# One encoder layer on one core: another order of SyncE's loads and stores in the mix and gate phases, and two embedding buffers instead of four

## The chip, the cores and the metric

The program runs on 1 core of one Trainium2 chip. A core has five engines that run their own instruction streams: PE (TensorE, matrix products and transposes), DVE (VectorE), ACT (ScalarE), POOL (GpSimd) and SP (SyncE, which here does nothing but issue DMA transfers). They wait for each other by semaphores. The metric is the device time of one execution in microseconds (us). Most executions of one kernel agree within 0.3%.

## The reference, cut to what matters

```
SEQ = 2048; D_MODEL = 1024; D_FF = 4096; D_PLE = 256; DEPTH = 1
hn = rms_norm(h, g_mix)
qd, kd, vd, qg, kg, vg = split(hn @ w_in)
od = diff_attention(rope(qd), rope(kd), vd, lam, g_subln)        # 4 heads
og = dilated_attention(rope(qg), rope(kg), vg)                   # 8 heads, 3 patterns, mixed by their
                                                                 # softmax denominators
h = h + concat(od, og) @ w_out
hn = rms_norm(h, g_mlp)
h = h + square(relu(hn @ w_up)) @ w_down
gate = sigmoid(rms_norm(h, g_ple) @ w_ple_gate)
h = h + gate * (p @ w_ple_proj)                                  # p: (2048, 256) embeddings
return rms_norm(h, g_final)
```

Everything is float32. The kernel splits each float32 operand into a high and a low part and makes each product from three matmuls (`matmul3`).

## The kernel before, in words

The 2048 tokens are 16 tiles of 128. Six phases follow each other: `project`, `differ` (differential attention), `dilated`, `Mix`, `Mlp` and `Gate`. Each phase has a program for each engine, and each engine runs its programs one after the other, strictly in the order in which they are written; nothing reorders them. The change touches SP's program in `Mix` and in `Gate`.

**Mix** (names begin with `d_`). For each tile t, SP loads `nd` (three unnormalised outputs of the dilated patterns, three transfers of 256 KB) and `md` (their maxima and sums, 24 KB) into one of two slots; `od` (the output of group A) into the left half of `mixed[t % 2]`; and `x` into `h[t % 4]`. DVE's `merge(t)` (L1507 to L1526) weighs `nd` by the sums, and POOL's `merge(t)` (L1598, L1602) adds the three parts into the right half of `mixed`, and increments `merged`. PE turns both halves (`turn`, L1619), ACT and DVE split them into high and low, and PE's `products(t)` makes `mixed @ w_out` in 48 matmuls. DVE's `residual(t)` (L1536) adds them to x in `h`; PE turns h one tile later (`turn_h`, L1355), DVE writes the turned tile times a gain to `xt` (`h_out`, L1556). SP stores h and xt to memory, and eight times loads an xt tile again for the MLP (`load_xt`).

PE's order in iteration t is: turn tile t+1, products of tile t, turn h of tile t-1. DVE's is: low parts of tile t+1, `merge(t + 2)`, `residual(t)`, `h_out(t - 1)`. SP's waits in Mix: `load_nd(t)` waits for POOL's merge of tile t-2 (its slot), `load_od(t)` for PE's turn of tile t-2, `load_x(t)` for the store of h of tile t-4 and for its turn, `store_h(t)` for the residual, `store_xt(t)` for `h_out(t)`.

**Gate** (names begin with `f_`). For each tile, PE turns h (`f_turned`, 8 transposes, L2079) and the embeddings (`f_e_turned`, 2 transposes, L2086), then makes `h @ w_ple_gate` (48 matmuls, `gate_acc`) and `p @ w_ple_proj` (12 matmuls, `emb_acc`). PE's loop turns tile t+1 and then makes the products of tile t. Behind the products of tile t come ACT's sigmoid, DVE's product with the gate (`gated`, L2184), POOL's sum (L2225), ACT's square (L2155), DVE's mean, POOL's root and DVE's `out` (L2197). SP loads h into `h[t % 4]` and the embeddings into `emb[t % 4]`, and stores `out`. `load_early` (in the MLP's program) loads h and embeddings of tiles 0 and 1, `load_rest` h of tiles 2 and 3.

Of the kernel before, what the change touches and what calls it, by code (L numbers as in the profile page):

```python
# [21 lines left out]
P = 128  # L22
SEQ = 2048
DM = 1024
TILES = SEQ // P
# [6 lines left out]
D_PLE = 256  # L32
# [16 lines left out]
class Kit:  # L49


    def __init__(self, nc, dram):
        self.nc, self.dram, self.sems = nc, dram, []
# [27 lines left out]
def place(kit, name, kb, shape, dt=F32):  # L81
    return Places(kit.nc, "", FIXED + int(kb * KB))(name, shape, dt)
# [5 lines left out]
class Fixed:  # L88
# [18 lines left out]
    def small(self, name, shape):  # L107
        t = self.sb(name, shape)
        assert self.sb.next <= FIXED
        return t  # L110
# [36 lines left out]
def project_phase(kit, block, fixed):  # L147
# [16 lines left out]
    with ExitStack() as mem:  # L164
# [86 lines left out]
        if True:  # L251
# [229 lines left out]
            def _(pe):  # L481
# [41 lines left out]

                pe.wait_ge(const_in, 32)
                turn(0)
                for n in range(NV):
                    for t in range(TILES):
                        if n == 0 and t + 1 < TILES:
                            turn(t + 1)
                        values(n, t)  # L530
# [753 lines left out]
class Mix:  # L1284
# [100 lines left out]
    def program(self, block, dilated, mlp):  # L1385
        nc, D, S, fixed = self.nc, self.D, self.S, self.fixed
        h, nd, md, mixed = self.h, self.nd, self.md, self.mixed
        NP, H, G = len(PATTERNS), MAPS, 2
        LATER = 8

        @block.sync
        def _(sp):
            def load_nd(t):
                if t >= 2:
                    sp.wait_ge(S["merged"], t - 1)
                for k in range(NP):
                    sp.dma_start(nd[t % 2][:, k * H:(k + 1) * H], D["nd"][k, t * P:(t + 1) * P]).then_inc(self.nd_in[t % 2], 16)
                sp.dma_start(md[t % 2][:].rearrange("p k h c -> p k (h c)"), D["md"][:, t * P:(t + 1) * P].rearrange(
                    "k p h c -> p k (h c)")).then_inc(self.nd_in[t % 2], 16)

            def load_x(t):
                if t >= 4:
                    sp.wait_ge(self.h_stored[t % 4], 16 * (t // 4))
                    self.wait_turned(sp, t - 4)
                sp.dma_start(h[t % 4][:], D["x"][t * P:(t + 1) * P]).then_inc(self.x_in[t % 4], 16)

            def store_h(t):
                sp.wait_ge(S["h"], 2 * t + 2)
                sp.dma_start(D["h"][t * P:(t + 1) * P], h[t % 4][:]).then_inc(self.h_stored[t % 4], 16)

            dilated.wait_stored(sp)
            load_nd(0)
            load_nd(1)
            load_x(0)
            load_x(1)
            self.load_gains(sp)
            load_nd(2)
            for t in range(TILES):
                if t + 3 < TILES:
                    load_nd(t + 3)  # L1420
                if t + 2 < TILES:
                    self.load_od(sp, t + 2)
                    load_x(t + 2)
                if t == TILES - 2:
                    self.wait_merged(sp)
                    mlp.load_up(sp, 0)
                if t:
                    store_h(t - 1)
                if t >= 2:
                    self.store_xt(sp, t - 2)  # L1430
                if 4 <= t < 4 + LATER:
                    self.wait_xt(sp, t - 4)
                    mlp.load_xt(sp, 0, t - 4)
            store_h(TILES - 1)
            self.store_xt(sp, TILES - 2)

        @block.scalar
        def _(act):
# [512 lines left out]
class Gate:  # L1951


    def __init__(self, kit, fixed, mlp):
        self.nc, self.D, self.fixed, self.mlp = kit.nc, kit.dram, fixed, mlp
        G, PC = 2, D_PLE // P
        self.w_hi = place(kit, "f_w_hi", 0, [P, KC, DM], F32R)
        self.w_lo = place(kit, "f_w_lo", 32, [P, KC, DM], F32R)
        self.raw = place(kit, "f_raw", 136.25, [P, KC // 2, DM])
        self.raw_b = place(kit, "f_raw_b", 48, [P, KC // 2, DM])  # L1960
        self.e_raw = place(kit, "f_e_raw", 96, [P, PC, DM])
        self.e_hi = place(kit, "f_e_hi", 80, [P, PC, DM], F32R)
        self.e_lo = place(kit, "f_e_lo", 96, [P, PC, DM], F32R)
        self.h = [place(kit, f"f_h{k}", kb, [P, DM]) for k, kb in enumerate((64, 76, 68, 72))]
        self.emb = [place(kit, f"f_emb{k}", kb, [P, D_PLE]) for k, kb in enumerate((152.25, 153.25, 134.25, 135.25))]
        self.xt_hi = [place(kit, f"f_xt_hi{k}", kb, [P, KC, P], F32R) for k, kb in enumerate((88, 104))]
        self.xt_lo = [place(kit, f"f_xt_lo{k}", kb, [P, KC, P], F32R) for k, kb in enumerate((92, 108))]
        self.et_hi = [place(kit, f"f_et_hi{k}", kb, [P, PC, P], F32R) for k, kb in enumerate((154.25, 132.25))]
        self.et_lo = [place(kit, f"f_et_lo{k}", kb, [P, PC, P], F32R) for k, kb in enumerate((155.25, 133.25))]
        self.gate = place(kit, "f_gate", 112, [P, G, GROUP])  # L1970
        self.gated = place(kit, "f_gated", 116, [P, G, GROUP])
        self.junk = place(kit, "f_junk", 120, [P, DM])
        self.out = [place(kit, f"f_out{k}", 124.25 + 4 * k, [P, DM]) for k in range(2)]
        self.gain_final = place(kit, "f_gain_final", 196.5, [P, DM])
        small = lambda n: fixed.small("f" + n, [P, 2])
        self.ssq, self.mean, self.rstd, self.ssq2, self.mean2, self.rstd2 = (
            small(n) for n in "ssq mean rstd ssq2 mean2 rstd2".split())
        with ExitStack() as mem:
            ps = lambda name, shape: mem.enter_context(kit.nc.psum_tensor("f_" + name, shape, F32))
            self.turned = ps("turned", [P, 2, 4 * P])  # L1980
            self.e_turned = ps("e_turned", [P, 4 * P])
            self.gate_acc = ps("gate_acc", [P, G, GROUP])
            self.emb_acc = ps("emb_acc", [P, G, GROUP])
        self.h_in = [kit.sem(f"f_h_in{k}") for k in range(4)]
        self.emb_in = [kit.sem(f"f_emb_in{k}") for k in range(4)]
        self.stored, self.w_in = (kit.sem_pair("f_" + s) for s in ("stored", "w_in"))
        self.gain_in, self.e_in = kit.sem("f_gain_in"), kit.sem("f_e_in")
        names = ("wa_hi wa_lo wb_scaled wb_hi wb_lo e_whi e_wlo ssq mean rstd turn hi lo e_turn e_hi e_lo gate_acc emb_acc gate gated "
                 "h3 ssq2 mean2 rstd2 out")
        self.S = {name: kit.sem("f_" + name) for name in names.split()}  # L1990
# [2 lines left out]
        sp.dma_start(self.h[t % 4][:], self.D["h2"][t * P:(t + 1) * P]).then_inc(self.h_in[t % 4], 16)  # L1993

    def load_emb(self, sp, t):
        if t >= 4:
            sp.wait_ge(self.S["e_turn"], t - 3)
        sp.dma_start(self.emb[t % 4][:], self.D["p"][t * P:(t + 1) * P]).then_inc(self.emb_in[t % 4], 16)

    def load_early(self, sp):  # L2000
        half = TILES // 2
# [68 lines left out]
    def turn(self, pe, t):  # L2070
        nc, S = self.nc, self.S
        pe.wait_ge(self.h_in[t % 4], 16 * (t // 4 + 1))
        for b in range(2):
            if t:
                pe.wait_ge(S["lo"], 2 * (t - 1) + b + 1)
            else:
                self.mlp.wait_squares(pe)
            for c in range(4):
                ins = nc.tensor.transpose(self.turned[:, b, c * P:(c + 1) * P],  # L2079
                                          self.h[t % 4][:, (4 * b + c) * P:(4 * b + c + 1) * P], self.fixed.ident[:])  # L2080
            ins.then_inc(S["turn"], 1)
        pe.wait_ge(self.emb_in[t % 4], 16 * (t // 4 + 1))
        if t:
            pe.wait_ge(S["e_lo"], t)
        for c in range(D_PLE // P):
            ins = nc.tensor.transpose(self.e_turned[:, c * P:(c + 1) * P], self.emb[t % 4][:, c * P:(c + 1) * P],  # L2086
                                      self.fixed.ident[:])
        ins.then_inc(S["e_turn"], 1)

    def program(self, block):  # L2090
        nc, D, S, fixed, mlp = self.nc, self.D, self.S, self.fixed, self.mlp
        G, PC = 2, D_PLE // P

        @block.sync
        def _(sp):
            for t in range(TILES // 2, TILES):
                mlp.wait_stored(sp, t)
            self.load_emb(sp, 2)
            self.load_emb(sp, 3)
            for t in range(TILES):  # L2100
                sp.wait_ge(S["out"], t + 1)
                if t + 4 < TILES:
                    self.load_h(sp, t + 4)
                    self.load_emb(sp, t + 4)
                sp.dma_start(D["out"][t * P:(t + 1) * P], self.out[t % 2][:]).then_inc(self.stored[t % 2], 16)
            for s in range(2):
                sp.wait_ge(self.stored[s], 16 * TILES // 2)
# [248 lines left out]
```

## Time and profile before

| | |
|---|---|
| Median of 3 runs | 3374.41 us (3371.46 to 3374.82) |
| The profiled execution's own time | 3371.46 us |
| Its span (first to last instruction) | 3369.4 us |
| PE busy | 3288.0 us, 98% |
| DVE / ACT / POOL busy | 49% / 37% / 25% |
| Mean granted TensorE clock | 0.993 |
| Moved by DMA | 316.46 MB, mean 94 GB/s |

An engine's share says how long it was busy, not whether it was waited for: the chain of waits tells that, and for a stretch the timeline of each engine. A time in brackets at the end of a timeline row is how long the engine had been idle before it, and what ended that. The issue of a DMA on SP (SPq) is not the transfer: how long a transfer took from issue to landing stands in the DMA view. Matmuls overlap: 389 ns is the length of one from start to modelled end, while they start about 227 ns apart.

### The profile page before, as it was taken

The numbers are of one execution on the slowest core, as the hardware profiler recorded it, in microseconds if no ns is written. First come the engines' busy times: TensorE is split into PE (matmuls) and PEld (weight loads), VectorE is DVE, ScalarE is ACT, GpSimd is POOL, SyncE is SP. The second block draws the span as 40 slices with busy tenths as digits, with TensorE's granted clock in tenths as the row PEclk, the third lists the DMA queues.
The fourth block names the chain that finished last, engine by engine and source line by source line (L and its number), as shares of the span: only waits on it lengthen the run. The fifth ranks groups of instructions, "written<-read, shape, count | busy, mean of one in ns | idle before, by whom it ended". The sixth has DMA issues, their size and how long they took to land.

```text
span 3369.4 us, 49728 instructions
## 1 busy us (share of the span) xinstructions
PE 3288.0 (98%) x18272; PEld 2833.2 (84%) x18272; DVE 1650.3 (49%) x3005; ACT 1239.7 (37%) x2269; POOL 846.4 (25%) x767
## 2 busy tenths in 40 slices
PE   8999999999999999998999999999999999999998
PEld 8988888888888899996888888888888888888887
DVE  5133344888888856655643333333533333333332
ACT  4011112777777777861222222211211112122432
POOL 2133330111111166742222222212122222222322
PEclk9999999999999999998999999999999999999999
DMA  5233337003032258746851111111521111112221
GB/s 178 80 113 115 125 125 181 26 27 83 20 83 54 61 115 204 181 121 200 255 211 50 50 40 47 50 50 50 185 80 50 49 38 49 50 50 81 91 85 54
DMA packets 248803, 316.46 MB, mean 94 GB/s; under 512 B 74416, under 2 KB 187440, under 8 KB 243376
## 3 DMA queue, kind: packets, MB, share of 16 engines
q1 hardware_dynamic: 245280, 307.82, 30.5%
q10 hardware_dynamic: 3344, 6.29, 0.7%
q8 instruction: 108, 1.77, 0.2%
q14 instruction: 71, 0.58, 0.1%
HBM read 221.39 MB, written 92.67 MB: 93 GB/s over the span
## 4 chain that ended last, share of the span: by engine, by line
PE 90%; DVE 5%; issue 1%; POOL 1%; DMA 1%; SPq 1%; ACT 1%; POOLq 0%; DVEq 0%
PE e_up_acc L138 7%; PE e_up_acc L140 7%; PE e_up_acc L139 7%; PE e_down_acc L140 7%; PE e_down_acc L138 7%; PE e_down_acc L139 7%; PE a_acc L140 5%; PE a_acc L139 5%; PE a_acc L138 5%; PE c_pv L846 5%; PE b_pv L986 4%; PE c_turned L835 3%; PE c_scores L827 3%; PE c_scores L828 3%; DVE c_neg_half L743 2%; DVE c_a_row L776 2%
## 5 line engine op out<-in xcount | busy, mean ns | idle before, releaser
L1887 DVE SCALAR_TENSOR_TENSOR e_h<-e_down_acc,g_inv,e_h 128x512 f32<-128x512 f32 x512 | 378.4, 749 | 814.6 <-PE e_down_acc L140 814.3
L138 PE MATMUL e_up_acc<-e_xt_hi,e_up_hi 128*128 128x512 f32 x1024 | 398.7, 389 | 0.0
L138 PE MATMUL e_down_acc<-e_down_hi,e_u_hi 128*128 128x512 f32 x1024 | 398.4, 389 | 0.0
L140 PE MATMUL e_up_acc<-e_xt_hi,e_up_lo 128*128 128x512 f32 x1024 | 398.4, 389 | 0.0
L140 PE MATMUL e_down_acc<-e_down_hi,e_u_lo 128*128 128x512 f32 x1024 | 398.4, 389 | 0.0
L139 PE MATMUL e_up_acc<-e_xt_lo,e_up_hi 128*128 128x512 f32 x1024 | 398.3, 389 | 0.0
L139 PE MATMUL e_down_acc<-e_down_lo,e_u_hi 128*128 128x512 f32 x1024 | 398.3, 389 | 0.0
L1906 POOL TENSOR_TENSOR e_sq<-e_r 128x512 f32<-128x512 f32 x128 | 134.8, 1053 | 1009.4 <-ACT e_r L1856 1009.4
L743 DVE TENSOR_REDUCE c_neg_half<-c_scores 128x1 f32<-128x1024 f32 x256 | 313.1, 1223 | 82.4 <-PE c_scores L828 82.4
L700 ACT ACTIVATE c_e<-c_scores,c_neg_max 128x1024 f32<-128x1024 f32 x256 | 287.1, 1121 | 58.1 <-DVE c_neg_max L750 50.0
L846 PE MATMUL c_pv<-c_v,c_at 128*128 128x128 f32 x2048 | 270.1, 275 | 0.4 <-ACT c_o L714 0.4
L1849 ACT CAST e_down_hi<-e_down_raw 128x2048 fp32r<-128x2048 f32 x32 | 61.2, 1914 | 545.6 <-PE e_down_acc L140 538.5
L846 PEld LDWEIGHTS c_pv<-c_v,c_at 128*128 128x128 f32 x2048 | 248.6, 192 | 0.5 <-ACT c_o L714 0.5
L827 PE MATMUL c_scores<-c_kt_hi,c_qs 128*128 128x512 f32 x512 | 223.6, 437 | 5.7 <-ACT c_e L700 5.4
L138 PEld LDWEIGHTS e_up_acc<-e_xt_hi,e_up_hi 128*128 128x128 f32 x1024 | 192.2, 188 | 40.2 <-DVE e_xt_lo L1759 0.4
L140 PEld LDWEIGHTS e_up_acc<-e_xt_hi,e_up_lo 128*128 128x128 f32 x1024 | 192.2, 188 | 39.9
L140 PEld LDWEIGHTS e_down_acc<-e_down_hi,e_u_lo 128*128 128x128 f32 x1024 | 192.2, 188 | 39.9
L139 PEld LDWEIGHTS e_down_acc<-e_down_lo,e_u_hi 128*128 128x128 f32 x1024 | 192.2, 188 | 39.9
L139 PEld LDWEIGHTS e_up_acc<-e_xt_lo,e_up_hi 128*128 128x128 f32 x1024 | 192.2, 188 | 39.8
L138 PEld LDWEIGHTS e_down_acc<-e_down_hi,e_u_hi 128*128 128x128 f32 x1024 | 192.2, 188 | 39.8
L1856 ACT ACTIVATE e_r<-e_up_acc 128x512 f32<-128x512 f32 x128 | 76.6, 599 | 389.6 <-PE e_up_acc L140 389.6
L828 PE MATMUL c_scores<-c_kt_lo,c_qs 128*128 128x512 f32 x512 | 202.6, 396 | 0.0
(168 smaller groups left out, 6674.3 us busy)
## 6 DMA issues: line engine op xcount, KB each, us to landing
s_qkt<-a_hl SPq DMA_DIRECT2D x128, 256.0 KB, 2.8
e_up_raw<-w_up_dram SPq DMA_DIRECT2D x32, 1024.0 KB, 5.3
e_down_raw<-w_down_dram SPq DMA_DIRECT2D x32, 1024.0 KB, 4.9
b_kt<-s_qkt SPq DMA_DIRECT2D x64, 256.0 KB, 9.3
a_w_raw<-w_in_dram SPq DMA_DIRECT2D x24, 512.0 KB, 5.3
d_nd<-s_nd SPq DMA_DIRECT2D x48, 256.0 KB, 3.1
b_qs<-s_qkt SPq DMA_DIRECT2D x32, 256.0 KB, 5.2
s_nd<-b_nout SPq DMA_DIRECT2D x16, 512.0 KB, 4.3
```

Of the source, the lines that this page charges most:

```text
L138: nc.tensor.matmul(out, lhs_hi, rhs_hi, start=first, stop=False)
L139: nc.tensor.matmul(out, lhs_hi, rhs_lo, start=False, stop=False)
L140: return nc.tensor.matmul(out, lhs_lo, rhs_hi, start=False, stop=last)
L700: nc.scalar.activation(e[:, n % 2, m, f * HALF:(f + 1) * HALF], bank(n, u), ACT.Exp, bias=neg_max[:, n % 2, m:m + 1], accum_out=sums[:, n ...
L743: nc.vector.tensor_reduce(neg_half[:, m, f:f + 1], bank(n, u), AX.X, ALU.max, negate=True).then_inc(S["halved"], 1)
L827: nc.tensor.matmul(found, queries, kt_hi[h % 2][:, m, cols], start=True, stop=False)
L828: ins = nc.tensor.matmul(found, queries, kt_lo[h % 2][:, m, cols], start=False, stop=True)
L835: ins = nc.tensor.transpose(turned[:, c * P:(c + 1) * P], a_row[:, n % 2, (4 * g + c) * P:(4 * g + c + 1) * P], ident[:])
L846: ins = nc.tensor.matmul(pv[:, :VD], at[:, s, c], v[h % 2][:, c], start=(c == 0), stop=(c == KT - 1))
L986: ins = nc.tensor.matmul(pv[:, w % 2, s * W1:(s + 1) * W1], et[:, w % 2, s * chunks + c], v[:, BASE[p] + r * CHUNKS[p] + j + c, side:side ...
L1887: nc.vector.scalar_tensor_tensor(out=tile, in0=self.down_acc[:, k % 4], scalar=self.fixed.inv[:, z * HT + t:z * HT + t + 1], in1=tile, op0 ...
L1906: nc.gpsimd.tensor_tensor(self.sq[:, k % 2], self.r[:, k % 2], self.r[:, k % 2], ALU.mult).then_inc(S["sq"], 1)
```

## The change

In `Mix`, SP's loop is written anew. The loads of `nd` and `od` are those of tile t+2 (before: `nd` of t+3, `od` of t+2), the load of x that of tile t+3 (before t+2), and the stores are those of h of tile t and xt of tile t-1 (before t-1 and t-2). The reloads of xt come one iteration earlier. In `Gate`, there are two embedding buffers instead of four (the semaphores and indices go with them), and SP issues, at the beginning of iteration t, the embeddings of tile t+1 and h of tile t+3, ahead of the wait for `out` of tile t and its store; before, h and embeddings of tile t+4 were issued after that wait and ahead of the store.

```diff
             load_nd(0)
             load_nd(1)
-            load_x(0)
-            load_x(1)
+            for t in range(3):
+                load_x(t)
             self.load_gains(sp)
-            load_nd(2)
             for t in range(TILES):
+                if t + 2 < TILES:
+                    load_nd(t + 2)
+                    self.load_od(sp, t + 2)
                 if t + 3 < TILES:
-                    load_nd(t + 3)
-                if t + 2 < TILES:
-                    self.load_od(sp, t + 2)
-                    load_x(t + 2)
+                    load_x(t + 3)
                 if t == TILES - 2:
                     self.wait_merged(sp)
                     mlp.load_up(sp, 0)
+                store_h(t)
                 if t:
-                    store_h(t - 1)
-                if t >= 2:
-                    self.store_xt(sp, t - 2)
-                if 4 <= t < 4 + LATER:
-                    self.wait_xt(sp, t - 4)
-                    mlp.load_xt(sp, 0, t - 4)
-            store_h(TILES - 1)
-            self.store_xt(sp, TILES - 2)
+                    self.store_xt(sp, t - 1)
+                if 3 <= t < 3 + LATER:
+                    self.wait_xt(sp, t - 3)
+                    mlp.load_xt(sp, 0, t - 3)
...
     def load_emb(self, sp, t):
-        if t >= 4:
-            sp.wait_ge(self.S["e_turn"], t - 3)
-        sp.dma_start(self.emb[t % 4][:], self.D["p"][t * P:(t + 1) * P]).then_inc(self.emb_in[t % 4], 16)
+        if t >= 2:
+            sp.wait_ge(self.S["e_turn"], t - 1)
+        sp.dma_start(self.emb[t % 2][:], self.D["p"][t * P:(t + 1) * P]).then_inc(self.emb_in[t % 2], 16)
...
-            self.load_emb(sp, 2)
-            self.load_emb(sp, 3)
             for t in range(TILES):
+                if t and t + 1 < TILES:
+                    self.load_emb(sp, t + 1)
+                if t and t + 3 < TILES:
+                    sp.wait_ge(S["out"], t)
+                    self.load_h(sp, t + 3)
                 sp.wait_ge(S["out"], t + 1)
-                if t + 4 < TILES:
-                    self.load_h(sp, t + 4)
-                    self.load_emb(sp, t + 4)
                 sp.dma_start(D["out"][t * P:(t + 1) * P], self.out[t % 2][:]).then_inc(self.stored[t % 2], 16)
```

SP in Gate, the first tiles, before. `f_emb_...` are the four embedding buffers, numbered 21059 to 21062.

```order
L1993 DMA f_h_21055<-s_h 128x1024
L1998 DMA f_emb_21059<-p_dram 128x256
L2105 DMA out_dram<-f_out_21074 128x1024
L1993 DMA f_h_21056<-s_h 128x1024
L1998 DMA f_emb_21060<-p_dram 128x256
L2105 DMA out_dram<-f_out_21075 128x1024
```

The same place in the changed kernel, with two embedding buffers, 21059 and 21060.

```order
L2100 DMA out_dram<-f_out_21072 128x1024
L1993 DMA f_emb_21059<-p_dram 128x256
L1988 DMA f_h_21055<-s_h 128x1024
L2100 DMA out_dram<-f_out_21073 128x1024
L1993 DMA f_emb_21060<-p_dram 128x256
L1988 DMA f_h_21056<-s_h 128x1024
```

Both begin behind the wait for `out` of tile 0. Before, the first embedding load there is that of tile 4; now it is that of tile 2, behind the store of `out`.

SP in the middle of Mix, before, from the store of an h tile on (`d_nd` 14760 and 14761 are the two slots, `d_h` the four tiles of h, `e_xt_lo` the reload of xt).

```order
L1409 DMA s_h<-d_h_14767 128x1024
L1361 DMA s_xt<-d_xt_14770 128x1024
L1733 DMA e_xt_lo<-s_xt 128x8x128
L1397 DMA d_nd_14760<-s_nd 128x512 x3
L1398 DMA g_md_14775<-s_md 128x3x16
L1338 DMA d_mixed_14774<-s_od 128x512
L1405 DMA d_h_14767<-x_dram 128x1024
```

The same place in the changed kernel.

```order
L1409 DMA s_h<-d_h_14767 128x1024
L1361 DMA s_xt<-d_xt_14770 128x1024
L1729 DMA e_xt_lo<-s_xt 128x8x128
L1397 DMA d_nd_14760<-s_nd 128x512 x3
L1398 DMA g_md_14775<-s_md 128x3x16
L1338 DMA d_mixed_14773<-s_od 128x512
L1405 DMA d_h_14767<-x_dram 128x1024
```

The kinds of transfers follow each other in the same order. What has changed is the tile of each: behind the store of h of tile 5 there stood `nd` of tile 10 and now stands `nd` of tile 8; `od` goes into the other half of `mixed`.

## Rows read from the trace of the kernel before

**Rows 1.** The page: its head, PE's busy time, the chain that ended last

```profile
span 3369.4 us, 49728 instructions
...
PE 3288.0 (98%) x18272; PEld 2833.2 (84%) x18272; DVE 1650.3 (49%) x3005; ACT 1239.7 (37%) x2269; POOL 846.4 (25%) x767
...
PE 90%; DVE 5%; issue 1%; POOL 1%; DMA 1%; SPq 1%; ACT 1%; POOLq 0%; DVEq 0%
```

**Rows 2.** Busy time by stretch; last: granted clock, DMA share, GB/s

```profile
3145.00:3349.00 204.00, 204.00 (x968) 170.39 (x967) 59.64 (x111) 65.11 (x121) 51.38 (x56) 1.00 0.23 75
```

**Rows 3.** Timeline, Gate, PE: start, duration, what, [idle before <-releaser]

```profile
3153.02 1.03 PE L2079 MATMUL f_turned<-g_ident,f_h 128*128 128x128 f32 x8
3153.89 0.38 PE L2086 MATMUL f_e_turned<-g_ident,f_emb 128*128 128x128 f32 x2
...
3167.75 1.03 PE L2079 MATMUL f_turned<-g_ident,f_h 128*128 128x128 f32 x8
```

**Rows 4.** Timeline, Gate, DVE

```profile
3153.27 0.69 DVE L2184 TENSOR_TENSOR f_gated<-f_emb_acc,f_gate 128x512 f32<-128x512 f32 x1 [0.67 <-PE f_emb_acc L140]
...
3157.36 1.28 DVE L2197 SCALAR_TENSOR_TENSOR f_out<-f_h,g_frstd,f_gain_final 128x1024 f32<-128x1024 f32 x1 [0.66 <-POOL g_frstd L2233]
```

**Rows 5.** Timeline, Gate, SP's issues

```profile
3158.68 0.33 SPq L1993 DMA_DIRECT2D f_h<-s_h  x1
3159.05 0.43 SPq L1998 DMA_DIRECT2D f_emb<-p_dram  x1
```

**Rows 6.** DMA issues, 3156 to 3320: KB each, median us to landing

```profile
out_dram<-f_out SPq DMA_DIRECT2D x11, 512.0 KB, 4.7
f_emb<-p_dram SPq DMA_DIRECT2D x11, 128.0 KB, 4.0
```

**Rows 7.** Timeline, beginning of Mix, PE: waits and the matmuls behind them

```profile
1522.22 0.79 PE L138 MATMUL d_acc<-d_wb_hi,d_mt_hi 128*128 128x512 f32 x1 [1.40 <-DVE d_mt_lo L1494]
...
1527.50 0.52 PE L138 MATMUL d_acc<-d_wb_hi,d_mt_hi 128*128 128x512 f32 x1
...
1530.14 0.39 PE L140 MATMUL d_acc<-d_wb_hi,d_mt_lo 128*128 128x512 f32 x1
...
1533.71 0.66 PE L1619 MATMUL d_m_turned<-g_ident,d_mixed 128*128 128x128 f32 x4 [2.74 <-DMA d_mixed<-s_od]
...
1549.27 1.11 PE L1619 MATMUL d_m_turned<-g_ident,d_mixed 128*128 128x128 f32 x4 [2.95 <-POOL d_mixed L1602]
```

**Rows 8.** The embeddings' tile from 3100 us on

```profile
DMA to landing us min/median/max: 2.1/3.9/5.0
```

**Rows 9.** Timeline, Mix, PE

```profile
1588.72 1.03 PE L1355 MATMUL d_h_turned<-g_ident,d_h 128*128 128x128 f32 x8
1589.59 1.04 PE L1619 MATMUL d_m_turned<-g_ident,d_mixed 128*128 128x128 f32 x8
...
1601.37 1.04 PE L1355 MATMUL d_h_turned<-g_ident,d_h 128*128 128x128 f32 x8
```

**Rows 10.** Timeline, Mix, DVE: the merge begins

```profile
1592.51 0.18 DVE L1507 TENSOR_REDUCE g_top<-g_md 128x8 f32<-128x24 f32 x1
```

**Rows 11.** Timeline, Mix, POOL: the merge ends

```profile
1597.30 1.29 POOL L1602 TENSOR_TENSOR d_mixed<-d_nd 128x512 f32<-128x512 f32 x1
```

**Rows 12.** Timeline, Mix, SP's issues

```profile
1591.20 1.40 SPq L1733 DMA_DIRECT2D e_xt_lo<-s_xt  x1
1598.62 1.28 SPq L1397 DMA_DIRECT2D d_nd<-s_nd  x3
1599.94 0.43 SPq L1398 DMA_DIRECT2D g_md<-s_md  x1
```

**Rows 13.** DMA issues, 1585 to 1593: KB each, us to landing

```profile
s_xt<-d_xt SPq DMA_DIRECT2D x1, 512.0 KB, 6.0
e_xt_lo<-s_xt SPq DMA_DIRECT2D x1, 512.0 KB, 7.2
...
g_md<-s_md SPq DMA_DIRECT2D x1, 24.0 KB, 3.1
```

More of the change, by code:

```diff
@@ L1964, in __init__ @@
         self.h = [place(kit, f"f_h{k}", kb, [P, DM]) for k, kb in enumerate((64, 76, 68, 72))]
-        self.emb = [place(kit, f"f_emb{k}", kb, [P, D_PLE]) for k, kb in enumerate((152.25, 153.25, 134.25, 135.25))]
+        self.emb = [place(kit, f"f_emb{k}", 152.25 + k, [P, D_PLE]) for k in range(2)]
         self.xt_hi = [place(kit, f"f_xt_hi{k}", kb, [P, KC, P], F32R) for k, kb in enumerate((88, 104))]
@@ L1984, in __init__ @@
         self.h_in = [kit.sem(f"f_h_in{k}") for k in range(4)]
-        self.emb_in = [kit.sem(f"f_emb_in{k}") for k in range(4)]
-        self.stored, self.w_in = (kit.sem_pair("f_" + s) for s in ("stored", "w_in"))
+        self.emb_in, self.stored, self.w_in = (kit.sem_pair("f_" + s) for s in ("emb_in", "stored", "w_in"))
         self.gain_in, self.e_in = kit.sem("f_gain_in"), kit.sem("f_e_in")
@@ L2081, in turn @@
             ins.then_inc(S["turn"], 1)
-        pe.wait_ge(self.emb_in[t % 4], 16 * (t // 4 + 1))
+        pe.wait_ge(self.emb_in[t % 2], 16 * (t // 2 + 1))
         if t:
@@ L2085, in turn @@
         for c in range(D_PLE // P):
-            ins = nc.tensor.transpose(self.e_turned[:, c * P:(c + 1) * P], self.emb[t % 4][:, c * P:(c + 1) * P],
+            ins = nc.tensor.transpose(self.e_turned[:, c * P:(c + 1) * P], self.emb[t % 2][:, c * P:(c + 1) * P],
                                       self.fixed.ident[:])
```

## The prediction

> **What bounds the kernel now.** I read the page first: its head gives the span and PE's busy share, and its section on the chain of waits gives 90% of the span to PE [rows 1]. So whatever makes PE wait is paid in full, and whatever other engines lose under PE costs nothing. Next, the windows view of the last phase: from 3145 to 3349 us PE is busy for all 204.00 us at a granted clock of 1.00 [rows 2]. There is no wait in it that the change could remove. Then the timelines of both edited phases, one tile each, engine by engine, to see how far ahead of PE each load arrives. The profiled execution took 3371.46 us around a span of 3369.4; the median of the runs shown is 3374.41, 2.95 us (0.09%) more. I sum against 3371.46.
>
> The change adds and removes no instruction. It moves DMA issues in SyncE's (SP's) program, and an issue can't go before an earlier one's wait has ended. So the question for each moved load is: after which wait does it stand now, and when does PE or DVE want it?
>
> **The last phase (gate).** Before, the embeddings of tile t+4 are loaded when `out` of tile t is there, into one of four buffers; PE turns them three tiles later. After, SP issues the load of tile t+1 behind its wait for `out` of tile t-1 and behind that tile's store. But PE turns tile t+1 ahead of the products of tile t, right after the last product of tile t-1. `out` of tile t-1 is what comes out of those products. So PE's next work now hangs on the end of a chain that until now ran underneath it.
> Call T the start of turning h (3153.02) [rows 3]. After it PE turns the embeddings at 3153.89, T+0.87, and the next tile's T is 3167.75, a period of 14.73. The last product is multiplied by the gate on DVE at 3153.27; `out` starts on DVE at 3157.36 and takes 1.28, to 3158.64 [rows 4]. SP issues the first DMA behind it at 3158.68 [rows 5], T+5.66. In the changed order that first DMA is the store of `out`; a store's issue takes 0.43 and the gaps are 0.04, so the embedding load is issued at T+6.13. An embedding load issued directly behind a 512 KB transfer takes 4.0 us to land [rows 6]; that is its place in the new order too. It lands at T+10.13, against T+0.87 when PE wants it: PE waits 9.26 us.
> Who waits with it: PE is in order, so the 60 matmuls of tile t are queued behind these two small transposes, and with them everything of the phase. Turning h of tile t+1 (0.87 us) stands ahead of the wait and stays where it is. h itself is still loaded four tiles ahead.
> How often: embeddings 0 and 1 are loaded early as before, 2 to 15 are not: 14 times. 14 x 9.26 = 129.6 us.
> Then the clock. Before, PE never waits in this phase. Behind a wait of 1.40 us early in the mix phase the products came 12 starts in 5.28 us (1522.22 to 1527.50, 0.44 each), then 11 in 2.64 us (0.24 each) [rows 7]: half the clock at first, as 1.2 against 2.4 GHz, and a loss of 12 x 0.20 = 2.4 us. With 9.26 us of waiting on every tile I take this loss each time: 14 x 2.4 = 33.6 us.
> Gate together: +163.2. Bounds: the fastest embedding load lands in 2.1 us [rows 8], which with no loss of clock gives 14 x 7.36 = 103; a landing as late as that of the store of `out`, 4.7 [rows 6], and 2.6 for the clock gives 14 x 12.56 = 176. I keep 4.0, since its row has the same transfer at the same distance behind one of the same size.
> The Trainium skill (DMA: Bandwidth & Descriptors, Anatomy of one DMA — SWDGE (gpsimd) path) fits a transfer as 2.0 us plus bytes over 436e3, for GpSimd's queue. By it 128 KB alone takes an estimated 2.3 us, near the 2.1 of the fastest load here, and 640 KB from the first issue on 3.5; the wait would then be about 0.9 us less on each tile, 13 us in all.
>
> **The mix phase.** Here the load set for the merge (three `nd` transfers, 0.75 MB, and `md`) of tile k was issued behind the store of h of tile k-5 and waited for its slot; now it is issued behind the stores of tile k-3 (h) and k-4 (xt) and, for eight tiles, behind a load of xt. The slot has long been free by then.
> Call P the start of turning h in a tile, 1588.72; the next is 1601.37, a period of 12.65 [rows 9]. DVE starts the merge of two tiles on at 1592.51, P+3.79 [rows 10]; POOL ends it at 1598.59 [rows 11], 6.08 later, P+9.87. PE turns `d_mixed` at 1589.59 [rows 9], the merged half as the last four of eight transposes about 0.44 later, and the half that this merge makes one period later, at 1602.68, P+13.96. The merge can start 4.1 us late, at P+7.9, before PE waits.
> In the new order the set is issued at the end of the burst (x, h, xt, load of xt), the last of which is issued at 1591.20 and takes 1.40 [rows 12]. That one lands 7.2 after its issue [rows 13], at 1598.4, P+9.7. By itself the set takes 1598.62 to 1599.94 + 3.1 = 1603.04, 4.42 us [rows 12, 13]. Low bound: it streams beside the burst and is there at 1592.60 + 4.42, P+8.3. High: all of it after the burst, P+14.1. The row nearest to it is that load of xt itself, 7.2 us for a transfer that is fourth in line, so I take it in line, less the 2.1 us that any transfer needs and that the queue covers: P+9.7+2.3 = P+12.0.
> From there: 12.0 + 6.08 + 0.05, PE turns at P+18.1, and from there to the P two tiles on are 1601.37 - 1590.03 = 11.34 us: a loop of 29.5 us over two tiles, 14.73 for one, +2.1. Without the load of xt the last landing is 6.0 instead of 7.2 from an issue 0.36 earlier: 1.56 less, +1.3. Eight tiles at 2.1 and three at 1.3 are 20.7 us. A wait of 2 us on a tile may cost clock: 2.4 us once in each loop at most, so 1.2 for a tile, 0 at least; I take 0.6, 6.6 us in all. Together +27; bounds by the same sum 11 x 0.24 = 3 and 11 x 3.1 + 13 = 47.
> The Trainium skill (DMA: Bandwidth & Descriptors, Queues, rings and completion order, HWDGE ordering) says that each DMA engine consumes the descriptors of SP's ring in ring order; this speaks for the set standing in line. The 7.2 of the fourth transfer agrees.
> At the start of the phase `od` of tile 2 is now loaded before the wait for h: the 2.74 us for which PE stands before 1533.71 go [rows 7]. But at 1549.27 PE waits for POOL's merge of tile 3 [rows 7], whose loads come no earlier: I book 0.
> At its end the first load of W_up moves behind the store of h of tile 13. ACT splits it only after the products of tile 14, a period of 12.65 later, and that covers it: 0. If it didn't, a transfer's time, some 5 us, once.
>
> **Sum.** 3371.46 + 163.2 + 27 = 3562 us, +5.6%.
>
> **Rivals.**
> A. Only the gate phase pays: the set lands beside the burst and the merge stays under the products. For it: 4.1 us of room, and a low bound of P+8.3 that is only 0.4 beyond it. Against it: the landing of 7.2. 3371.46 + 163 = 3535.
> B. The clock doesn't fall: the waits stay but the 33.6 + 6.6 us go. For it: the short gaps. Against: the slow products after a wait shorter than this one. 3522.
> C. The queue is worse than taken: in the mix phase the set is served wholly after the burst (+47), and embeddings land as late as 4.7 us: 3371.46 + 47 + 176 = 3594.
> D. The change doesn't do what it says: SP's wait for `out` ends early enough that the embeddings are hidden. They would have to land by T+0.87, and `out` alone ends at T+5.62, so this asks that the chain from DVE be 9.3 us shorter. Then only mix pays: 3398.
> E. Faster: at the start of the mix phase the earlier `od` takes out the gap of 2.74 us and its slow products (2.4): 3366, if the merge's set lands by P+7.9 and embeddings by T+0.87. It decides from there, and both are missed, the second by 9 us.
>
> **How the numbers follow.** Forecast 0.56, A 0.20, B 0.08, C 0.13, D 0.02, E 0.01. The range from 3515 to 3600 takes in the forecast, A, B and C and leaves out the corners of the bounds. A measurement of this kernel tells 0.2%, about 7 us, from no change. Faster by over that 0.01 (E), within it 0.01 (D with nothing in mix), slower 0.98.
>
> **What would show it.** Gate: PE idle ahead of `f_e_turned` about 9 us, 14 times, put down to the DMA of `f_emb`; period of turning h 26.4; products in 0.63 us at first; PE clock lower in the last slices. Mix: DVE idle ahead of `g_top`, put down to the DMA of `md` or `nd`; PE idle ahead of `d_m_turned`, released by POOL, about 2 us; period 14.7. MLP unchanged. The forecast is wrong if PE's wait in the gate phase is under 7 us or over 11, or if the mix phase grows by less than 5 us or more than 50.

## The result, and the profile after

| | before | after |
|---|---|---|
| Median | 3374.2 us (3371.46 to 3374.82, 4 runs) | 3550.62 us (3549.66 to 3551.06, 4 runs) |
| Ratio after / before | | 1.0524, 95% interval 1.0506 to 1.0542 |
| Profiled execution: its time, its span | 3371.46, 3369.4 us | 3547.25, 3545.2 us |
| Mean granted TensorE clock | 0.993 | 0.976 |

The change makes the kernel 176 us slower (5.2%). Forecast were 3562 us and a range of 3515 to 3600; the measured 3550.62 lies inside it, 11 us below the point.

The page of the changed kernel, the lines that answer to [rows 1]:

```profile
span 3545.2 us, 49728 instructions
...
PE 3323.4 (94%) x18272; PEld 2855.4 (81%) x18272; DVE 1652.6 (47%) x3005; ACT 1240.8 (35%) x2269; POOL 845.7 (24%) x767
...
PE 82%; DVE 6%; issue 6%; POOL 3%; DMA 2%; ACT 0%; SPq 0%; POOLq 0%; DVEq 0%
```

The instructions are the same in number (49728) and the busy times of DVE, ACT and POOL are the same within 0.2%. PE is busy 35 us longer, since some matmuls ran at the lower clock, and it stands still for 222 us (3545.2 - 3323.4) instead of 81: 35 + 140 are the 176 us of the two spans. Its share of the chain that ended last fell from 90% to 82%. The waits of PE name where (us in total, times, the longest):

```profile
PE f_e_turned L2081 <- DMA f_emb<-p_dram: 111.5, 14, 8.6
PE d_m_turned L1615 <- POOL d_mixed L1598: 33.3, 10, 5.7
PE c_turned L835 <- DVE c_a_row L776: 32.3, 64, 1.4
```

The first wait didn't exist before. The second is new to about 23 us (its first three of 10, 9.9 us, are at the beginning of Mix, where before had two of together 6.9). The third stands in a phase that the change doesn't touch, and was 31.4 before.

One tile of Gate in the changed kernel, PE (answers to [rows 3]):

```profile
3249.11 1.03 PE L2074 MATMUL f_turned<-g_ident,f_h 128*128 128x128 f32 x8
3258.05 0.69 PE L2081 MATMUL f_e_turned<-g_ident,f_emb 128*128 128x128 f32 x2 [7.91 <-DMA f_emb<-p_dram]
3258.39 0.78 PE L138 MATMUL f_gate_acc<-f_w_hi,f_xt_hi 128*128 128x512 f32 x1
...
3262.27 0.40 PE L138 MATMUL f_gate_acc<-f_w_hi,f_xt_hi 128*128 128x512 f32 x1
...
3273.88 1.03 PE L2074 MATMUL f_turned<-g_ident,f_h 128*128 128x128 f32 x8
```

Its `out` on DVE and SP's issues (answer to [rows 4, 5]):

```profile
3253.42 1.28 DVE L2192 SCALAR_TENSOR_TENSOR f_out<-f_h,g_frstd,f_gain_final 128x1024 f32<-128x1024 f32 x1 [0.66 <-POOL g_frstd L2228]
```

```profile
3254.74 0.34 SPq L2100 DMA_DIRECT2D out_dram<-f_out  x1
3255.12 0.43 SPq L1993 DMA_DIRECT2D f_emb<-p_dram  x1
```

With T, as in the prediction, the start of turning h (3249.11): `out` ends at T+5.59, the store is issued at T+5.63, the embeddings at T+6.01; PE resumes at T+8.94, where before it went on at T+0.87. The period is 24.77 instead of 14.73. Of the 10.04 us more, 8.07 are the later start of the two small transposes, and 1.97 come behind them: nine starts from 3258.39 to 3262.27 are 0.43 apart, the lower of the two clock levels (1.2 and not 2.4 GHz), and not 0.23. Over thirteen tiles of the phase the period is 24.1 to 26.2 us, 24.8 in the mean.

Mix in the changed kernel, PE, one pair of tiles (answers to [rows 9]):

```profile
1640.44 1.03 PE L1355 MATMUL d_h_turned<-g_ident,d_h 128*128 128x128 f32 x8
...
1653.12 1.04 PE L1355 MATMUL d_h_turned<-g_ident,d_h 128*128 128x128 f32 x8
...
1659.52 1.11 PE L1615 MATMUL d_m_turned<-g_ident,d_mixed 128*128 128x128 f32 x4 [4.93 <-POOL d_mixed L1598]
...
1673.35 1.03 PE L1355 MATMUL d_h_turned<-g_ident,d_h 128*128 128x128 f32 x8
```

and DVE's start of the merge, which now waits for its loads (answers to [rows 10]; it didn't wait there before):

```profile
1621.65 0.18 DVE L1503 TENSOR_REDUCE g_top<-g_md 128x8 f32<-128x24 f32 x1 [9.40 <-DMA g_md<-s_md]
1624.91 1.28 DVE L1532 TENSOR_TENSOR d_h<-d_acc,d_h 128x512 f32<-128x512 f32 x2
...
1652.51 0.19 DVE L1503 TENSOR_REDUCE g_top<-g_md 128x8 f32<-128x24 f32 x1 [8.20 <-DMA g_md<-s_md]
```

The first period here is 12.68, as before; the second 20.23. In the middle of the phase every second tile stands still for some 5 us and the ones between don't wait at all. From the turning of h of tile 1 (1564.06) to that of tile 14 (1762.32) are 198.3 us, against 163.8 before (1563.38 to 1727.13): the middle of Mix grew by 34.5 us. The two stretches tell what these are: PE stands still for 23.4 us (198.26 - 174.82), where before it didn't, and is busy 11.1 us longer at a granted clock of 0.94 (last but two) and not 1.00. Before, then after:

```profile
1563.38:1727.13 163.75, 163.75 (x825) 138.37 (x824) 93.48 (x188) 38.29 (x70) 33.85 (x22) 1.00 0.66 212
```

```profile
1564.06:1762.32 198.26, 174.82 (x826) 145.50 (x825) 94.04 (x188) 38.93 (x70) 33.57 (x22) 0.94 0.55 185
```

The MLP is untouched: from 1760 to 3130 us PE is busy for the whole 1370 us.

### The profile page after: what moved, and what is told of

Same layout as the page of the kernel before. It is cut to its first block, busy times and chain, and to the rows that moved or that the text cites. A ratio compares the mean times of both kernels' runs of the same rounds, so it can differ in the third digit from the quotient of the medians.

```text
span 3545.2 us, 49728 instructions
## 1 busy us (share of the span) xinstructions
PE 3323.4 (94%) x18272; PEld 2855.4 (81%) x18272; DVE 1652.6 (47%) x3005; ACT 1240.8 (35%) x2269; POOL 845.7 (24%) x767
## 4 chain that ended last, share of the span: by engine, by line
PE 82%; DVE 6%; issue 6%; POOL 3%; DMA 2%; ACT 0%; SPq 0%; POOLq 0%; DVEq 0%
PE e_up_acc L138 7%; PE e_up_acc L139 7%; PE e_up_acc L140 7%; PE e_down_acc L138 6%; PE e_down_acc L140 6%; PE e_down_acc L139 6%; PE a_acc L138 5%; PE a_acc L139 5%; PE a_acc L140 5%; PE c_pv L846 5%; PE b_pv L986 4%; PE c_turned L835 3%; PE b_scores L1238 2%; PE c_scores L827 2%; PE c_scores L828 2%
```

## The experiments

All times are medians, and each ratio is to runs of the kernel before on the same chip (its medians there were 3373.97 to 3374.67 us).

**1 and 2. Each part alone.** The first kernel has the changed `Gate` class and the old `Mix`, the second the changed SP program of `Mix` and the old `Gate`.

> Only the Gate part of the change; Mix as before. Theory: the two parts add, and the gate's is the larger. In the changed kernel's trace the period of turning h went from 14.73 to 24.8 us, 14 times, so this kernel should stand at about 3374 + 14 x 10.1 = 3515 us (3508 to 3522). Rival: the parts interact (a late Mix shifts loads of later phases), and the gate alone costs the whole 176 us or much less than 130.

> Only the Mix part of the change; Gate as before. Theory: what is left of the 176 us, about 35 us, is Mix: 3409 us (3402 to 3416), with PE standing ahead of the turn of the merged half on every second tile, 3.5 to 6 us. Rival: Mix alone costs nothing, since its waits were of the whole kernel's making: 3374.

Measured: Gate alone 3515.96 us, ratio 1.0414 (1.0397 to 1.0431), +141.3. Mix alone 3407.49 us, ratio 1.0095 (1.0078 to 1.0112), +32.8. Together 174.1, against 176.4 for the whole change: the two parts add, and 80% is Gate. The waits of PE say the same. Gate alone, then Mix alone:

```profile
PE f_e_turned L2085 <- DMA f_emb<-p_dram: 112.4, 14, 8.6
```

```profile
PE d_m_turned L1615 <- POOL d_mixed L1598: 32.1, 14, 4.8
```

**3. Gate with the embeddings one tile further ahead.** Two buffers as in the change, the same place in SP's program:

```diff
-                if t and t + 1 < TILES:
-                    self.load_emb(sp, t + 1)
+                if t + 2 < TILES:
+                    self.load_emb(sp, t + 2)
```

> Gate part, but with the embeddings of tile t+2 in the place where those of tile t+1 were loaded; still two buffers, same place in the program, same waits; Mix as before. Theory: it is the tile, not the number of buffers, that makes PE wait: the load is then there one tile early, PE doesn't wait, 3374 us (3370 to 3378). Rival: two buffers are too few, since the slot must first be turned: PE waits on and the kernel stands above 3400.

Measured: 3374.01 us, ratio 0.9998 (0.9988 to 1.0008). The whole loss of Gate is gone. The stretch of [rows 2] in this kernel:

```profile
3145.00:3349.00 204.00, 204.00 (x967) 170.44 (x966) 61.44 (x111) 65.24 (x123) 50.85 (x55) 1.00 0.22 76
```

PE is busy for all of it, as before. So the number of buffers isn't the cause: it is which tile is loaded behind the wait for `out`.

**4. Mix with the merge's set one tile further ahead.** All other moves of the change in Mix stay:

```diff
+            load_nd(2)
             for t in range(TILES):
+                if t + 3 < TILES:
+                    load_nd(t + 3)
                 if t + 2 < TILES:
-                    load_nd(t + 2)
                     self.load_od(sp, t + 2)
```

> Mix part, but with nd and md of tile t+3 (not t+2) at the head of iteration t and those of tile 2 ahead of the loop; everything else of the Mix part (x one tile earlier, stores one tile earlier, reloads of xt one iteration earlier) stays; Gate as before. Theory: Mix's whole loss is that the merge's set is one tile late; 3374 us (3366 to 3378), with PE's wait for od at the start of the phase gone. Rival: the stores or x in their new places cost by themselves (queue of the transfers): 3385 or more.

Measured: 3373.35 us, ratio 0.9995 (0.9986 to 1.0005). The loads of x and the stores, one tile earlier, cost nothing (from the turning of h of tile 1 to that of tile 14 this kernel takes 163.7 us, as before); the lateness of the set is all of Mix's loss. The expectation that PE's wait for `od` goes was missed (6.1 us in three places, where before has 6.9), and this kernel couldn't have met it: its `od` is issued behind the set of tile t+3, as before, so it tells nothing of an earlier `od`.

**5. The embeddings ahead of the store.** The Gate part, with the load behind the same wait for `out`, but issued before the store:

```diff
                 sp.wait_ge(S["out"], t + 1)
+                if t + 2 < TILES:
+                    self.load_emb(sp, t + 2)
                 sp.dma_start(D["out"][t * P:(t + 1) * P], self.out[t % 2][:]).then_inc(self.stored[t % 2], 16)
```

(The load of tile t+1 at the head of the iteration goes, and so does the wait for `out` of tile t-1 ahead of the load of h, which the iteration before has already had; the load of tile t+2 here is the same one, issued 0.4 us earlier.)

> Gate part alone, with the embedding load of the same tile issued behind the same wait for out but ahead of the store of out (512 KB) instead of behind it. Theory: the load waits for DVE's chain as before, but is no longer behind another transfer: one issue (0.38 us) and 0.8 us of landing (2.9 to 2.1) less on each of 14 tiles, about 16 us less than the Gate part alone: 3500 us (3494 to 3506). Rival: the landing of a load doesn't depend on the store in front of it, only the issue's 0.4 us go: 3510.

Measured: 3501.82 us, ratio 1.0376 (1.0359 to 1.0393); 14.1 us less than Gate alone. The landing of the embeddings in Gate alone and then in this kernel (min, median, max):

```profile
DMA to landing us min/median/max: 2.8/2.9/3.6
```

```profile
DMA to landing us min/median/max: 2.0/2.0/2.1
```

The row of its PE says where the rest stays:

```profile
3242.74 0.69 PE L2085 MATMUL f_e_turned<-g_ident,f_emb 128*128 128x128 f32 x2 [6.62 <-DMA f_emb<-p_dram]
```

The store in front costs 0.9 us of landing and one issue of 0.38: 14 x 1.3 = 18 by the rows, 17 between the two profiled executions (3518.16 and 3501.03), 14 between the medians. Of the 6.6 us that are left of each wait, 2.0 are the landing of the load itself, and 4.6 pass until SP may issue it, behind the chain from the last product to `out`; no order of the transfers behind that wait removes either.

**6. PE kept at work during the wait.** Gate alone, with 64 further transposes on PE ahead of the wait, into columns that nobody reads:

```diff
+        if t >= 2:
+            for k in range(64):
+                nc.tensor.transpose(self.e_turned[:, D_PLE + (k % 2) * P:D_PLE + (k % 2 + 1) * P],
+                                    self.h[t % 4][:, (k % 8) * P:(k % 8 + 1) * P], self.fixed.ident[:])
         pe.wait_ge(self.emb_in[t % 2], 16 * (t // 2 + 1))
```

> Gate part alone, with 64 further transposes on PE (some 7 us, into columns of the PSUM tile that nobody reads) between turning h and the wait for the embeddings, on 14 tiles. They fill the wait and don't lengthen it if they end before the load lands (0.87 + 7.0 = 7.9 us against 9.0). Theory: of the 10.1 us a tile 2 are the clock that falls in the wait; with PE at work it stays up, and the kernel is faster than the Gate part alone by 14 x 2 = 27 us though it does more: 3489 us (3484 to 3498). Rival: the 2 us have another cause (late splits, PSUM): 3516 or more.

Measured: 3490.67 us, ratio 1.0341 (1.0324 to 1.0359), 25.3 us faster than Gate alone with 896 transposes more. One tile of it:

```profile
3236.06 1.03 PE L2078 MATMUL f_turned<-g_ident,f_h 128*128 128x128 f32 x8
3236.93 7.15 PE L2085 MATMUL f_e_turned<-g_ident,f_h 128*128 128x128 f32 x64
3245.01 0.44 PE L2089 MATMUL f_e_turned<-g_ident,f_emb 128*128 128x128 f32 x2 [0.92 <-DMA f_emb<-p_dram]
3245.20 0.48 PE L138 MATMUL f_gate_acc<-f_w_hi,f_xt_hi 128*128 128x512 f32 x1
```

The embeddings are turned at T+8.95, as late as in the changed kernel (T+8.94); only what follows is quicker. The granted clock (last but two) from 3180 to 3480 us, in Gate alone and then in this kernel:

```profile
3180.00:3480.00 300.00, 203.36 (x839) 165.52 (x838) 55.17 (x96) 58.89 (x108) 43.61 (x48) 0.84 0.13 44
```

```profile
3180.00:3480.00 300.00, 285.63 (x1707) 249.51 (x1705) 58.78 (x102) 62.80 (x114) 47.90 (x52) 1.00 0.14 46
```

So nearly 2 us of each tile's 10 are the clock: 25 of Gate's 141 us, shown by taking them away.

**7. The set ahead of the reload of xt.** Mix alone, with the reload moved behind the set of the next iteration:

```diff
+                if 4 <= t < 4 + LATER:
+                    self.wait_xt(sp, t - 4)
+                    mlp.load_xt(sp, 0, t - 4)
                 if t + 3 < TILES:
                     load_x(t + 3)
...
-                if 3 <= t < 3 + LATER:
-                    self.wait_xt(sp, t - 3)
-                    mlp.load_xt(sp, 0, t - 3)
```

> Mix part alone, with the reload of xt (512 KB, eight times) issued behind the merge's set of the next iteration instead of just ahead of it. Theory: the set stands in line behind the burst; with 512 KB less in front it lands some 1.3 to 2 us earlier, and each of the four or five long waits of PE shortens by about that: 3400 us (3395 to 3404) against 3407 for the Mix part alone. Rival: the set's landing is limited by when it is issued and by its own small packets: 3407.

Measured: 3395.53 us, ratio 1.0060 (1.0044 to 1.0077), 12 us less than Mix alone. That is a third of Mix's loss, for 512 KB less in front of the set in eight tiles, and it has two halves. In Mix alone the first transfer of those eight sets is issued at P+4.4 in the mean, and the merge that waits for the set starts at P+12.8, 8.4 us later (P, as in the prediction, is the start of turning h). Here they are P+3.4 and P+10.8, 7.4 us. So 1 us is the earlier issue, since the reload's own issue is no longer ahead, and 1 us is the shorter line. The landing of `md`, the last transfer of the set, from 1575 to 1700 us, in Mix alone and then here:

```profile
DMA to landing us min/median/max: 4.7/5.6/6.0
```

```profile
DMA to landing us min/median/max: 3.5/4.6/5.7
```

The set does stand in line.

**8. The set ahead of the stores too.** Mix alone, with the next iteration's set and `od` right behind the load of x:

```diff
+                if t == 0:
+                    load_nd(2)
+                    self.load_od(sp, 2)
-                if t + 2 < TILES:
-                    load_nd(t + 2)
-                    self.load_od(sp, t + 2)
                 if t + 3 < TILES:
                     load_x(t + 3)
+                    load_nd(t + 3)
+                    self.load_od(sp, t + 3)
```

> Mix part alone, with the merge's set and od of the next iteration issued right behind the load of x, ahead of that iteration's stores of h and xt and its reload of xt. The set is still wanted by the same merge. Theory: the loss comes from three 512 KB transfers in front of the set and from SP standing in its waits for the stores (which themselves come late on every second tile, since DVE does the residual behind the merge). With both gone the set is issued about 1.5 us behind P, lands by P+8, within 0.2 us of where the merge may still begin without a wait: 3377 us (3372 to 3384). Rival: the time from issue to landing is what is too long, wherever it stands: 3395 or more.

Measured: 3375.92 us, ratio 1.0004 (0.9995 to 1.0014). The set is for the same merge as in the change, issued 2 to 5 us earlier (about P+1.5), and Mix's loss is gone from the total. DVE still waits for the set, but PE's waits for the merge fall from 32.1 us in Mix alone to 14.8 (before: 6.9). One merge, and then PE's waits:

```profile
1619.50 0.19 DVE L1505 TENSOR_REDUCE g_top<-g_md 128x8 f32<-128x24 f32 x1 [3.88 <-DMA g_md<-s_md]
```

```profile
PE d_m_turned L1617 <- POOL d_mixed L1600: 14.8, 7, 6.1
```

PE turned h at 1611.76 here, so the merge starts at P+7.7, just within the P+7.9 that the prediction worked out as the last moment without a wait of PE. The eight merges of experiment 7 start between P+7.5 and P+8.7 here, P+8.0 in the mean. That is 4.7 us earlier than in Mix alone: 2.9 are the earlier issue, 1.8 the shorter line. SP's waits for the stores and the transfers in front were moved together, so their shares of the earlier issue aren't told apart.

The total hides two amounts. From the turning of h of tile 1 to that of tile 14 this kernel takes 168.4 us, 4.7 more than before. From PE's first turn of `d_mixed` to the turning of h of tile 1 it takes 59.4, against 63.3: `od` is earlier here too, and PE's waits for it fall from 6.9 us to 2.0.

**9. Both parts, both loads one tile further ahead.** Experiments 3 and 4 in one kernel.

> The whole change with both loads one tile further ahead: embeddings of t+2 in Gate, nd and md of t+3 in Mix. Theory: no wait is left that before didn't have: 3373 us (3369 to 3377), not told from before. Rival: the earlier od at the start of Mix makes it 3 to 6 us faster than before: 3369.

Measured: 3375.86 us, ratio 1.0004 (0.9994 to 1.0014): not told from before. No version here beats the kernel before.

## Why the prediction was right, and where its sizes were off

- **Gate, the wait.** The step "PE's next work hangs on `out` of the tile before" held: 14 waits, put down to the DMA of the embeddings, and experiment 3 takes them all away. The term was too large: PE resumes at T+8.94, not T+10.13. Of the 1.19 us, 0.12 are the earlier issue (`out`'s store took 0.34 there and not 0.43), and 1.1 the landing: 2.9 us, where I took 4.0. My row for 4.0 was a load behind a load of 512 KB; in the changed kernel it stands behind a store of 512 KB. "The same transfer at the same distance behind one of the same size" wasn't the same; what was issued behind it differed too (a store of 512 KB before, a load of 512 KB after), and no run tells the two apart. 14 x 1.19 = 17 us of the forecast. The measured wait, 8.07 us, lies between the low bound of 7.36 and my 9.26. The Trainium skill's fit for GpSimd's queue (DMA: Bandwidth & Descriptors, Anatomy of one DMA — SWDGE (gpsimd) path), 2.0 us plus bytes over 436e3, gave for the bytes of both transfers an estimated 3.5 us from the first issue on; measured on SP's queue are 0.38 + 2.9 = 3.3, and 2.0 for the embeddings issued first. It came nearer than my row. By that fit the wait is 4.47 - 3.50 = 0.97 us less on a tile, 13.6 in all, where the prediction has 0.9 and 13.
- **Gate, the clock.** 2.4 us a tile forecast, 1.97 measured in the trace and 25.3 / 14 = 1.8 by experiment 6: nine slow starts and not twelve. 14 x 0.43 = 6 us of the forecast. Rival B, that the clock doesn't fall, is out.
- **Mix, the mechanism.** Rival A, that the merge stays under the products, is out: the waits of DVE and PE are there. That the set is late because it stands in line behind the burst is shown in part: from first issue to merge it takes 8.4 us in Mix alone, 7.4 with one transfer less in front (experiment 7), 6.5 with only the load of x in front (experiment 8), and 4.42 by itself before [rows 12, 13]. The rest is that SP issues it late. Experiment 4 shows that nothing else of the Mix part costs. The Trainium skill's rule of ring order (DMA: Bandwidth & Descriptors, Queues, rings and completion order, HWDGE ordering) is borne out by the 1 us of landing that one transfer less in front takes off (4.6 us for `md` and not 5.6, experiment 7).
- **Mix, the sizes.** 27 us were forecast, 34.5 are in the trace of the middle of Mix and 32.8 in experiment 2. The set was there later than P+12.0: the merges behind a reload of xt start between P+12.1 and P+15.0 (eight tiles, mean 13.2), for instance 1621.65 - 1608.34 = 13.3. The waits of PE come to 23.4 us and not 20.7, and the lower clock behind them to 11 and not 6.6.
- **Mix, the shape.** I spread the loop of two tiles evenly, 14.7 each. It goes 12.7 and 20. The trace shows why this can be: DVE is in order, and its residual stands behind the merge. In the row above, the merge waited until 1621.65 and the residual began at 1624.91, 3.3 us behind the end of the products, so SP's store of h and with it the next set are issued late: the set's first transfer goes out at 1628.35, P+6.75, against 1612.08, P+3.74, one tile before. The forecast had left the burst where it was in the kernel before, its last issue at P+2.5 on every tile; that is the step that missed. The next residual isn't held up, and so on in turns. This reading isn't tested by itself; experiment 8 takes away both the line and SP's waits for the stores.
- **Late tiles.** POOL's first addition of a merge takes 2.18 us in the later tiles (at 1655.93) and 1.28 in the earlier ones (at 1638.51). It did so before the change too (2.20 at 1633.89, 1.29 at 1621.25), but the prediction took 6.08 us for the whole merge from an early tile. This adds about 0.9 us to each later loop.
- **Nothing at Mix's beginning and end.** The end held: there is no wait for W_up. The beginning was booked at 0 and gained about 2 us. As forecast, the wait of 2.74 us for `od` is gone there, and part of it comes back in later waits (4.67 for the merge where before has 2.95). From PE's first turn of `d_mixed` to the turning of h of tile 1 are 61.9 us, in experiments 2 and 7 61.6 and 61.7; before took 63.3, and the four other kernels with the old Mix 62.5 to 64.3 (61.7 against 63.7 in the means). The first turn before, then after:

```profile
1500.06 0.72 PE L1619 MATMUL d_m_turned<-g_ident,d_mixed 128*128 128x128 f32 x4 [1.70 <-DMA d_mixed<-s_od]
```

```profile
1502.19 0.63 PE L1615 MATMUL d_m_turned<-g_ident,d_mixed 128*128 128x128 f32 x4 [2.12 <-DMA d_mixed<-s_od]
```

So Mix as a whole costs about 33 us while its middle grew by 34.5.
- **The sum.** Gate 163.2 forecast and 141 measured, Mix 27 and 33 to 35: two misses of opposite sign, which leave the forecast 11 us above the median. The mechanism of Gate was right; that the sum came so near is in part luck, as 6 to 8 of the 22 us by which Gate was taken too high are cancelled by Mix.

## What to carry to other kernels

Before a load is moved in an in-order queue, write down two tiles: the one whose result the queue waits for ahead of it, and the one that the consumer will want next. If the wait is for the very work that the consumer has just ended, the whole chain behind that work becomes PE's wait, once for every tile, and another buffer doesn't help. And where several transfers go out at once, put the one that is wanted first at the head: behind the same wait, the place ahead of one store was worth 14 us in Gate; in Mix, a place ahead of the stores, of SP's waits for them and of the reload gave back the 33, some 4 of them at the beginning of the phase.

## What the runs showed of the hardware that I had not expected

- A 128 KB load issued 0.4 us behind a 512 KB **store** landed in 2.9 us (with a 512 KB load behind it), one issued as far behind a 512 KB **load** in 4.0 (with a 512 KB store behind it, before), and one issued first in 2.0 (experiment 5). The store itself took 3.0 us when it was first in the line. In the changed kernel, from 3200 to 3500 us:

```profile
out_dram<-f_out SPq DMA_DIRECT2D x12, 512.0 KB, 3.0
f_h<-s_h SPq DMA_DIRECT2D x11, 512.0 KB, 4.2
f_emb<-p_dram SPq DMA_DIRECT2D x12, 128.0 KB, 2.9
```

- Work whose result nobody reads, put where PE would stand still, made the kernel of Gate alone faster by 25 us: the granted clock from 3180 to 3480 us rose from 0.84 to 1.00 (experiment 6).
